# Modulation vectors of a two-layer hybrid decoder: the sum over k taken by VectorE in four half buffers, the sum over partitions by TensorE with ones

**Profile.** One profiled execution on the slowest core, in us unless ns is written; L12 is line 12 of the kernel. 1 busy time (PEld: TensorE's weight loads), 2 busy tenths in 40 slices (PEclk: granted clock), 3 DMA queues, 4 the chain that ended last, 5 costly groups with the idle time before them and its releaser, 6 DMA issues.

```text
span 1730.6 us, 22319 instructions
## 1 busy us (share of the span) xinstructions
PE 1583.6 (92%) x8046; PEld 926.0 (54%) x8047; DVE 528.2 (31%) x1095; ACT 369.6 (21%) x709; POOL 71.5 (4%) x245
## 2 busy tenths in 40 slices
PE   4999999989989998888979999998998999889985
PEld 3777785464444444443457788755444454434442
DVE  1412168343312222111244112864322222121213
ACT  1124235021111111111121233512111111111112
POOL 0111100000020000000000100000002100000000
PEclk9999999989999999999989999998999999999998
DMA  9987731187999999999967553206699999999995
GB/s 362 331 286 245 266 128 49 55 316 284 401 409 409 397 409 409 409 409 409 407 199 267 196 170 116 101 20 238 231 395 409 409 397 409 409 408 409 409 407 234
DMA packets 177490, 528.87 MB, mean 306 GB/s; under 512 B 18784, under 2 KB 64072, under 8 KB 173280
## 3 DMA queue, kind: packets, MB, share of 16 engines
q1 hardware_dynamic: 163872, 481.47, 73.1%
q0 software_dynamic: 8064, 42.00, 6.2%
q10 hardware_dynamic: 5440, 3.90, 0.8%
HBM read 526.27 MB, written 1.05 MB: 305 GB/s over the span
## 4 chain that ended last, share of the span: by engine, by line
PE 74%; DMA 14%; DVE 8%; issue 2%; ACT 1%; SPq 0%; ACTq 0%; DVEq 0%
PE pb L1610 18%; PE pb L1663 13%; PE pb L1579 11%; PE pb L1573 5%; PE pb L1674 5%; PE pb L1621 5%; DMA ring_rest<-in_exp_down 4%; PE pb L1821 4%; DMA ring<-in_exp_down 4%; DMA ring_first<-in_exp_down 4%; PE pb L1511 2%; PE pb L1595 2%; DMA ada_first<-in_ada_w 1%; PE pb L1640 1%; PE pb L1832 1%
## 5 line engine op out<-in xcount | busy, mean ns | idle before, releaser
L1610 PE MATMUL pb<-ring,xe 128*32 128x512 f32 (+2 forms) x1056 | 251.2, 609 | 12.8 <-DMA ada_w<-in_exp_up 7.1
L1579 PE MATMUL pb<-hT,ring 128*128 128x256 f32 x1024 | 233.2, 388 | 3.4 <-ACT hT L608 2.2
L1579 PEld LDWEIGHTS pb<-hT,ring 128*128 128x128 f32 x1024 | 196.8, 194 | 45.9 <-issue 15.0
L1024 DVE SCALAR_TENSOR_TENSOR h<-sg,wslot,pb 128x256 f32<-128x256 f32 x56 | 26.9, 481 | 441.6 <-ACT sg L612 401.1
L1663 PE MATMUL pb<-ring,hidT 128*64 128x512 f32 (+2 forms) x480 | 130.5, 662 | 26.6 <-DMA ring_first<-in_exp_down 15.4
L1073 DVE TENSOR_TENSOR ylo<-pb,yhi 128x512 fp32r<-128x512 f32 x112 | 77.5, 692 | 237.5 <-ACT yhi L635 237.5
L1610 PE MATMUL pb<-ada_w,xe 128*32 128x512 f32 (+2 forms) x432 | 140.6, 610 | 4.1 <-DMA ring_rest<-in_exp_up 4.1
L1610 PEld LDWEIGHTS pb<-ring,xe 128*32 128x32 f32 (+2 forms) x1056 | 76.5, 130 | 119.7 <-issue 119.1
L1621 PE MATMUL pb<-pick,xthi 128*128 128x256 f32 x480 | 134.2, 314 | 1.9 <-issue 1.7
L1610 PE MATMUL pb<-ring_rest,xe 128*64 128x512 f32 (+2 forms) x448 | 130.9, 596 | 1.8 <-DMA ring<-in_exp_up 1.8
L612 ACT ACTIVATE sg<-pb 128x256 f32<-128x256 f32 x60 | 22.9, 385 | 505.3 <-PE pb L1610 492.2
(11 more groups left out here) (343 smaller groups left out, 1765.7 us busy)
## 6 DMA issues: line engine op xcount, KB each, us to landing
ring<-in_exp_gate SPq DMA_DIRECT2D x132, 512.0 KB, 14.0
ring<-in_exp_up SPq DMA_DIRECT2D x132, 512.0 KB, 15.4
ring<-in_exp_down SPq DMA_DIRECT2D x60, 1024.0 KB, 16.3
ring<-in_w_in SPq DMA_DIRECT2D x44, 1024.0 KB, 5.8
ada_w<-in_ada_w POOLq DMA_DIRECT2D x40, 1024.0 KB, 7.3
ring_rest<-in_exp_down SPq DMA_DIRECT2D x40, 1024.0 KB, 16.8
ring_rest<-in_exp_gate SPq DMA_DIRECT2D x56, 512.0 KB, 14.1
ring_rest<-in_exp_up SPq DMA_DIRECT2D x56, 512.0 KB, 15.6
```

Of the source, the lines that this page charges most:

```text
L1024: V.scalar_tensor_tensor(h[:, 0, :], sg[:, 0, :], wslot[:, :], pb[4][:, DE:2 * DE], ALU.mult, ALU.mult).then_inc(S["h_ready"], 1)
L1579: ins = M(bank[:, T * c:T * c + T], w, hT[:, k, :], start=k == 0, stop=k == KD - 1)
L1610: ins = M(pb[4][room * side:room * side + room, :], xe[:, q // 2, kk, at:at + room], w[:, :, k, :], start=kk == 0, stop=kk == KD - 1)
```

**Timings so far.**

- median of 3 runs: 1734.86 us (1731.06 to 1739.5)
- profiled execution, its own time: 1732.43 us
- span of the profile: 1730.6 us
- mean granted TensorE clock: 0.963
- PE busy: 1583.6 us (92%), 8046 instructions
- DVE busy: 528.2 us (31%), 1095 instructions
- ACT busy: 369.6 us (21%)
- loads of ada_w by GpSimd: 40 of 1024 KB, 7.3 us from issue to landing
- chain that ended last: PE 74%, DMA 14%, DVE 8%, issue 2%, ACT 1%

**Task.**

```python
DEPTH = 2; D_MODEL = 1024; SEQ = 256; N_ADA = 6          # float32 throughout
c_act = jax.nn.silu(c)                                   # (1, 1024)
for l in range(DEPTH):
    mod = c_act @ ada_w[l] + ada_b[l]                    # (1, 1024) @ (1024, 6144)
    sh_m, sc_m, g_m, sh_f, sc_f, g_f = jnp.split(mod, N_ADA, axis=-1)
    h = modulate(rms_norm(x, norm_mix_w[l]), sh_m, sc_m)
    mix = hybrid_mixer(h, w_in[l], ..., w_out[l])        # SSD, HGRN2 and RG-LRU heads, one in- and one out-projection
    x = x + g_m[:, None, :] * mix
    h = modulate(rms_norm(x, norm_ffn_w[l]), sh_f, sc_f)
    x = x + g_f[:, None, :] * moe_ffn(h, ...)            # 64 experts, top 8, one shared
return rms_norm(x, final_norm_w)
```

**Modification.** VectorE now forms, per partition, the sum over the eight k of c_act times ada_w, 1024 columns at a time (a "half": ten of them, eight parts each, so 80 VectorE instructions of 128x1024). The two old buffers are used as four places of 1024 columns; the running sum stays in the place of its first part. When a half is summed, TensorE sums it over the partitions with two matmuls of ones, behind in-projection units 4, 8, 11, 12, 15, 18 and once after them in layer 0, and behind 5, 9 and 12 in layer 1. The sums are placed at fixed points in VectorE's program. The loads are 80 of 512 KB; a load waits for the one two before it to land and for its place to be free. The load behind `clear_moe` is now the fourth. A semaphore of the last norm is replaced by another.

```diff
-ADA_UNITS = [(n, k) for n, (_, _, part) in enumerate(ADA_PASSES) for k in range(0, KD, 1 if part == "A" else 2)]
+HALVES = [(n, h) for n, (_, _, part) in enumerate(ADA_PASSES) if n for h in range(2 if part == "A" else 1)]
...
-ADA_SLOTS = {0: (1, 1, 2, 1, 1, 1, 2, 2, 1, 1, 2, 1, 2, 2, 2, 2, 1, 2, 1, 0, 0, 0, 0),
-             1: (0, 0, 0, 1, 1, 1, 1, 1, 1, 1, 0, 1, 1, 0, 1, 0, 1, 0, 1, 0, 0, 0, 0)}
+ADA_LAST = N_W
+ADA_AT = {0: {4: 0, 8: 1, 11: 2, 12: 3, 15: 4, 18: 5, ADA_LAST: 6}, 1: {5: 7, 9: 8, 12: 9}}
...
+            def ada_loads(l, ms):
...
+                        if v >= 2:
+                            pool.wait_ge(ada_full[v % 2], 16 * (v // 2))
+                        held = ADA_PLACES[v][1]
+                        if held and held[0] == "sum":
+                            pool.wait_ge(ada_turned, held[1] + 1)
+                        elif held:
+                            pool.wait_ge(ada_used, ADA_START + held[1] + 1)
+                        ada_load(v)
+                        if m == ms[0] and k == 2:
+                            clear_moe(l)
...
+            def ada_sums(l, count):
+
+                end = KD * (max(ADA_AT[l].values()) + 1)
+                for v in range(summed[0], min(summed[0] + count, end)):
+                    m, k = divmod(v, KD)
+                    dve.wait_ge(ada_full[v % 2], 16 * (v // 2 + 1))
+                    total = ada_part(KD * m)
+                    if k == 0:
+                        ins = V.tensor_scalar(total, total, cact[:, k:k + 1], None, ALU.mult)
+                    else:
+                        dve.wait_ge(ada_used, ADA_START + v)
+                        ins = V.scalar_tensor_tensor(total, ada_part(v), cact[:, k:k + 1], total, ALU.mult, ALU.add)
+                    ins.then_inc(ada_used, 1)
+                    summed[0] = v + 1
...
+                if l == 0:
+                    ada_sums(l, 3)
                 for i in range(6):
                     wait_pe_unit(dve, l, U_W + i)
                     conv(i, xbcT, (R_CW, CH_XBC), 2 * i, R_CB, S["conv"])
+                    if l == 0 or i:
+                        ada_sums(l, 2)
...
+                ada_sums(l, 2)
                 dve.wait_ge(S["lam_exp"], 3)
...
+                ada_sums(l, 2)
                 dve.wait_ge(S["acum_done"], 1)
...
+                ada_sums(l, 2)
                 for c in range(2):
                     dve.wait_ge(S["xh_ready"], 2 * c + 2)
...
+                    ada_sums(l, 3)
...
                 for q in range(9):
                     if q < 8:
                         diff(q)
+                    ada_sums(l, 1)
                     if q:
                         masked(q - 1)
                     if q in (3, 5, 7):
                         y_group((q - 3) // 2)
+                    ada_sums(l, 2)
                 y_group(3)
...
+            def ada_half(m, bank):
+
+                n, h = HALVES[m]
+                pe.wait_ge(ada_rows, n)
+                pe.wait_ge(ada_used, ada_summed(m))
+                for g in range(2):
+                    row = 64 * h + 32 * g
+                    ins = M(bank[row:row + 32, :], ones[:, 0:32], ada_part(KD * m)[:, 512 * g:512 * g + 512], start=True, stop=True,
+                            skip_group_check=True)
+                ins.then_inc(ada_turned, 1)
...
-                for v in ada_units(l, i):
-                    ada_unit(v)
+                if i in ADA_AT[l]:
+                    ada_half(ADA_AT[l][i], pb[2])
```

More of the change, by code:

```diff
@@ L144, with ada_summed, ada_places, ada_ends @@
     ADA_PASSES += [(_l, 1, "A"), (_l, 1, "B")] + ([(_l + 1, 0, "A"), (_l + 1, 0, "B")] if _l + 1 < L else [])
-ADA_UNITS = [(n, k) for n, (_, _, part) in enumerate(ADA_PASSES) for k in range(0, KD, 1 if part == "A" else 2)]
+HALVES = [(n, h) for n, (_, _, part) in enumerate(ADA_PASSES) if n for h in range(2 if part == "A" else 1)]
 ADA_BUFS = 2
 ADA_START = KD
-ADA_SLOTS = {0: (1, 1, 2, 1, 1, 1, 2, 2, 1, 1, 2, 1, 2, 2, 2, 2, 1, 2, 1, 0, 0, 0, 0),
-             1: (0, 0, 0, 1, 1, 1, 1, 1, 1, 1, 0, 1, 1, 0, 1, 0, 1, 0, 1, 0, 0, 0, 0)}
-def ada_units(l, slot):
-    first = ADA_START + sum(sum(ADA_SLOTS[q]) for q in range(l)) + sum(ADA_SLOTS[l][:slot])
-    return range(first, first + ADA_SLOTS[l][slot])
+ADA_LAST = N_W
+ADA_AT = {0: {4: 0, 8: 1, 11: 2, 12: 3, 15: 4, 18: 5, ADA_LAST: 6}, 1: {5: 7, 9: 8, 12: 9}}
+assert [m for at in ADA_AT.values() for m in at.values()] == list(range(len(HALVES)))
+def ada_summed(m):
+    return ADA_START + KD * m + KD
+def ada_places():
+    places, last = [], [None] * 4
+    free = [0, 1, 2, 3]
+    for v in range(KD * len(HALVES)):
+        m, k = divmod(v, KD)
+        p = free.pop(0)
+        places.append((p, last[p]))
+        last[p] = ("sum", m) if k == 0 else ("part", v)
+        if k:
+            free.append(p)
+        if k == KD - 1:
+            free.append(places[KD * m][0])
+    return places
+ADA_PLACES = ada_places()
+def ada_ends(m):
+    return m + 1 == len(HALVES) or HALVES[m + 1][0] != HALVES[m][0]
 def ada_passes_done(l, slot):
-    u = ada_units(l, slot).start
-    return sum(ada_ends(v) for v in range(u))
+    return 1 + sum(ada_ends(m) for q in range(l + 1) for at, m in ADA_AT[q].items() if q < l or at < slot)
 def ada_pass(l, i, part):
     return ADA_PASSES.index((l, i, part))
-def ada_ends(u):
-    return u + 1 == len(ADA_UNITS) or ADA_UNITS[u + 1][0] != ADA_UNITS[u][0]
-assert sum(sum(s) for s in ADA_SLOTS.values()) == len(ADA_UNITS) - ADA_START
 def slot_of(u):
@@ L366, in build, with ada_part @@
         out_sem = sem("out_stored")
-        final = sem("final")
+        ada_turned = sem("ada_turned")
         turn_banks = [pb[i] for i in (0, 1, 3, 6)]
         S = {n: sem(n) for n in MIX_SIGNALS + MOE_SIGNALS}
+        def ada_part(v):
+            p = ADA_PLACES[v][0]
+            return ada_w[:, p // 2, 1024 * (p % 2):1024 * (p % 2) + 1024]
         def ring_unit(u):
@@ L637, in _ @@
             act.wait_ge(parts_made, 1)
[L639 to L644, removed]
-            def ada_copies(l, slot):
-                for u in ada_units(l, slot):
-                    if ada_ends(u):
-                        ada_copy(u)
+            def ada_copies(l, slot):
+                m = ADA_AT[l].get(slot)
+                if m is not None and ada_ends(m):
+                    n = HALVES[m][0]
+                    _, i, part = ADA_PASSES[n]
+                    act.wait_ge(ada_turned, m + 1)
+                    A((ada_ffn if i else ada_mix)[:, "AB".index(part), :], pb[6 if slot == ADA_LAST else 2][:, :],
+                      ACT.Copy).then_inc(ada_rows, 1)
             small_params(0)
@@ L751, in _ @@
                     from_unit(W_LG + k, lru_g[:, 2 * k:2 * k + 2, :], ACT.Gelu_apprx_tanh).then_inc(S["w_act"], 1)
+                ada_copies(l, ADA_LAST)
                 decay(1)
@@ L840, in _ @@
                 act.wait_ge(x_done, 4 * L + 2 * t + 2)
-                A(xo[:, t, :], x[:, t, :], ACT.Square, accum_out=ss[:, t:t + 1]).then_inc(final, 1)
-                act.wait_ge(final, 2 * t + 1)
-                A(ss[:, 2 + t:3 + t], ss[:, t:t + 1], ACT.Sqrt, scale=1.0 / D, bias=eps[:, :]).then_inc(final, 1)
+                A(xo[:, t, :], x[:, t, :], ACT.Square, accum_out=ss[:, t:t + 1]).then_inc(S["ss_mix"], 1)
+                act.wait_ge(S["ss_mix"], 2 * TT + 2 * t + 1)
+                A(ss[:, 2 + t:3 + t], ss[:, t:t + 1], ACT.Sqrt, scale=1.0 / D, bias=eps[:, :]).then_inc(S["ss_mix"], 1)
         @block.gpsimd
@@ L862, in bias_load, with ada_load @@
                 pool.dma_start(rows, src).then_inc(bias_in[b], 16)
-            def ada_load(u):
-                n, k = ADA_UNITS[u]
+            def ada_load(v):
+                m, k = divmod(v, KD)
+                n, h = HALVES[m]
                 l, i, part = ADA_PASSES[n]
[L868 to L877, removed]
+                c = 3 * D * i + (D * h if part == "A" else 2 * D)
+                pool.dma_start(ada_part(v), w[l, :, k, c:c + D]).then_inc(ada_full[v % 2], 16)
             def bias_add(n):
@@ L886, in bias_add @@
                 G.tensor_tensor(rows, rows, ada_bias[:, b, :], ALU.add).then_inc(ada_biased, 1)
[L888 to L896, removed]
             def clear_moe(l):
@@ L912, in clear_mix @@
                 pool.sem_inc(mix_clear, 1)
+            def ada_loads(l, ms):
+                for m in ms:
+                    n, h = HALVES[m]
+                    if h == 0:
+                        bias_load(n)
+                    for k in range(KD):
+                        v = KD * m + k
+                        if v >= 2:
[8 more added lines that the diff above has]
+                            clear_moe(l)
+                    if h == 0 and m != ms[0]:
+                        bias_add(n - 1)
             def visit_columns():
@@ L939, in _ @@
             pool.wait_ge(first_in[-1], 32)
-            u = ADA_START
             for l in range(L):
-                end = u + sum(ADA_SLOTS[l])
+                ms = list(ADA_AT[l].values())
```

(33 more changed lines are left out.)

**Effect.** The edit hardly moved the run time (+0.32%).

The changed kernel takes 1741.14 us (median of 7 runs, 1739.97 to 1744.36) against 1736.91 us for the kernel before in the same runs (1731.06 to 1740.09): ratio 1.0032, 95% interval 1.002 to 1.0045. It is about 4 us slower; the forecast was 1710 us. The traced execution took 1739.97 us.

The account below looks back on a forecast made before the run. TensorE was taken to set the mixer's time, with the expert stage moving forward with the mixer's end. 28 us spared + 2 at the loads' start - 5 of new waits = 25 us less, about 1710 us, range 1696 to 1726 us.

Parts of the forecast that it names:

- what TensorE is spared: Mixer: forty modulation units, about 38 us, leave TensorE; ten halves return 9.5 us, so 28 us less, 19 in layer 0.
- VectorE's added work: Mixer: 80 instructions of 128x1024 at 1226 ns add 98 us, 69 in layer 0; VectorE has room, but not everywhere.
- The forecast wait ahead of the first masked decay: Ten sums, 12 us, before the first masked decay: new waits of 3 to 5 us in layer 0, 1 in layer 1.
- the start of the loads: Mixer start: the third unit's load wait, some 7 us of TensorE time, goes; 5 us come back.
- new wait for the second convolution: VectorE waits for fourth and fifth loads behind the clearing, ahead of the convolution TensorE needs for unit 3: 5 us.
- that a load is there when its sum is due: Mixer: sums priced at VectorE's 1226 ns each; in the sum, load waits counted only for the fourth and fifth loads.
- The way to a slower kernel: Mixer: VectorE's in-order waits on a shared DMA delay some 20 units by 2 us or more; 1745 us; slower 0.06.

**Why the prediction was wrong.**

**The main cause.** The kernel was forecast to gain 25 us and lost 4 us. Nearly all of the gap lies in layer 0's mixer, forecast to gain 17 us, which lost 8 us, because the loads of ada_w came late for VectorE's sums. With four places, one of them kept by the running sum, the loads could not run ahead: GpSimd could not issue the next one until TensorE had turned the last sum, for 8 to 10.5 us at four points and 1.9 us at a fifth (38.8 us in all), or until VectorE had used a part (20.1 us). VectorE runs its program in order, so it waited 73.3 us for loads, with convolutions and masked decays that TensorE needs behind them. With eight places in place of four, and the same loads, sums and matmuls, the kernel took 1715.5 us instead of 1741.1 us, and VectorE's waits for loads fell to 28.8 us. With two more loads let out ahead of a clearing of semaphores as well, it took 1708.4 us. That the time rose above the kernel before at all, by 4 us, is not explained by this: the mixers together are about even, and the rest lies in the expert stages.

**The account of layer 0**, from its first in-projection unit to its first out-projection unit, in us of TensorE; the last column is what is left when idle time and modulation matmuls are taken off. "Later clearing" is the run with two more loads ahead of the clearing, "sums of 8 columns" the one in which each VectorE sum handles 8 columns in place of 1024 and every wait stays:

| kernel | length | idle | modulation matmuls | all other matmuls |
|---|---|---|---|---|
| before | 230.8 | 4.2 | 28.5 | 198.1 |
| changed | 239.1 | 25.8 | 7.8 | 205.5 |
| eight places | 215.6 | 10.1 | 6.9 | 198.6 |
| eight places, later clearing | 211.8 | 6.6 | 6.9 | 198.3 |
| four places, sums of 8 columns | 234.5 | 21.1 | 7.8 | 205.5 |

The change took 20.7 us of modulation matmuls off (forecast 19 us), and brought 21.6 us of idle time and 7.4 us on the same other matmuls: together the 8.3 us by which the stretch grew.

**Right: what TensorE is spared.** The forecast took 38 us off for forty modulation units and put 9.5 us back for ten halves, the pairs of matmuls with ones. A unit takes 0.99 us on the chain and a half 0.98 us at full clock. In layer 1, where TensorE waited only 1.4 us for a sum and 0.8 us for a masked decay, the mixer gained 6.7 to 7.3 us of the forecast 8; with eight places it gained 10.4 to 11.0 us, more than forecast.

**Right: VectorE's added work, if the loads are there.** 98 us were forecast, 69 of them in layer 0; its busy time grew by 97.4 us, and the sums of layer 0 took 68.2 us. It had room: with eight places, cutting each sum from 1024 to 8 columns moved layer 0's out-projection by 1.3 us only and layer 1's mixer by 0.1 us. With four places the same cut moved them by 4.7 and 7.2 us, so there the work did cost time, though TensorE's 2.2 us of waits in layer 1 do not account for the 7.2 us. The forecast wait ahead of the first masked decay, 3 to 5 us from ten sums in a row, came out as 1.4 us (0.66 and 0.72 us) with eight places; the 9.2 us (8.07 and 1.13 us) with four places were late loads for the most part, as 7.8 us (5.20 and 2.56 us) of them stayed when the sums were cut to 8 columns.

**Wrong: the start of the loads.** The forecast let go 7 us that TensorE had stood before the load of its third modulation unit, and let 5 us come back as a new wait for the second convolution. The old wait was only 1.74 us of TensorE time: the load had taken 9.47 us, but TensorE worked through most of it, as the kernel before shows:

```profile
62.71 1.06 PE L1511 MATMUL pb<-ada_w,cact 128*32 128x512 f32 x8 [1.74 <-DMA ada_w<-in_ada_w]
```

The new wait for the second convolution was 5.39 us. The net was a loss of 3.7 us, not a gain of 2 us.

**Wrong, and the step that failed: that a load is there when its sum is due.** Sums were priced by VectorE's work alone, and a wait for their loads was put at nothing behind the first ones; measured were 73.3 us of VectorE's waits and 21.6 us more idle time of TensorE in layer 0. What was not asked is when a place comes free. Before, a buffer was freed by the matmuls that used it, right behind each unit. Now one place in four is freed by a matmul at ten fixed points of the program, and the other three by VectorE's sums. The way to a slower kernel, given as 1745 us and near the measured 1741 us, had named VectorE's waits for loads; but it put them down to a shared DMA, and slower had a chance of 0.06 only. With eight places, the same bytes and again two loads of 512 KB in flight, most of the waits went, though a load took no less time to land (5.8 us or more against 5.5 us).

**Left out: the clock after a wait.** TensorE's granted clock over 34 to 250 us was 0.98 before, 0.92 after, and 0.97 with eight places. In the 7.8 us after its wait of 8.07 us it worked at 0.50, 1.2 GHz. Of the 29.0 us by which idle time and longer matmuls ate the gain in layer 0, 7.4 us are matmuls that took longer; with eight places these are back to within 0.5 us of the kernel before. The same pattern, TensorE waiting for data and starting again at half clock, is told by the Trainium skill (TensorE: Matmul & The Clock Gate, "HAM oscillation — how this bites in real kernels"); this trace agrees, with the 0.50 above. That VectorE starts nothing out of order is stated by the Trainium skill too (TensorE: Matmul & The Clock Gate, "Architectural detail: the array is 16× 32×32, not 1× 128×128"); the trace agrees: a masked decay stood behind three sums, which had waited 4.61 and 1.37 us for loads, and TensorE waited 5.20 us for it.

**What stays open.** The expert stages, which the change does not touch, were longer in every trace with the change (551.1 to 556.0 us and 553.8 to 555.2 us) than in the two without it (548.0 and 550.1 us; 552.6 us twice). Against the second trace of the kernel before they make 3.8 us of the 4.5 us difference, as the mixers' loss and gain nearly cancel (8.0 us and 7.3 us). The runs do not tell a cause from spread. Open too is how much of the lateness comes from the kept sum and how much from having few places at all, and whether a third load in flight would take the remaining 28.8 us of VectorE's waits.

**What to carry to other kernels.**

When work moves from one engine to another, follow the buffers as well as the instructions: for each buffer, what frees it, at what point of that engine's program, and what is queued behind the load that waits for it. A running sum kept in one of few rotating buffers takes it out of the rotation until its reader comes; here no load went out for 8 to 10.5 us at a time. And optional work placed ahead of critical work on an engine that runs in order hands every delay of its inputs to the critical work: try more places first. Here sums 128 times smaller moved layer 0's out-projection forward by 4.7 us, and four more places by 23.6 us.

**What was not expected of the hardware.**

Two matmuls of 32 columns into two column groups take as long as four into four groups did: 0.98 us for a half against 0.99 us for a unit. A wait can cost more than its length: the two units behind the 5.39 us wait for the second convolution took 15.75 us, where two take 14.08 us elsewhere in the same trace, which adds about a third of the wait. With eight places, a wait of 1.56 us was followed by an out-projection unit of the usual 7.03 us.
